# Pooling mixer inside the input projection, key and value rows turned and stored inside prompt attention

**Profile.** The page is one execution under the profiler, slowest core; times in us unless marked ns, Lnnn a source line. Parts: engine busy times, 40 slices in busy tenths (PEclk is TensorE's granted clock), DMA queues, the critical chain, the costliest instruction groups (busy, mean ns, idle before and its releaser), DMA issues. The chain is left out here.

```text
span 2886.1 us, 35447 instructions
## 1 busy us (share of the span) xinstructions
PE 2491.1 (86%) x13616; PEld 2092.3 (72%) x13616; DVE 1517.5 (53%) x3449; ACT 732.3 (25%) x1801; POOL 437.6 (15%) x534
## 2 busy tenths in 40 slices
PE   6957466799999869999989987788999997699997
PEld 4634223579999758999967663365799996699996
DVE  1043222277885697555313563534788757945552
ACT  2134244123332272111021121102233315611111
POOL 1000575001112201212001120000011121021110
PEclk9976677899999999999989987799999999999998
DMA  7655686237889916999623204313488896199992
GB/s 284 234 194 187 212 286 212 109 148 289 340 338 398 426 45 281 426 426 426 261 94 119 90 1 160 146 59 147 163 323 345 352 425 259 70 425 425 424 423 100
DMA packets 103528, 726.86 MB, mean 252 GB/s; under 512 B 13298, under 2 KB 15929, under 8 KB 25409
## 3 DMA queue, kind: packets, MB, share of 16 engines
q1 hardware_dynamic: 56257, 405.82, 35.6%
q0 software_dynamic: 47104, 318.79, 28.1%
HBM read 711.43 MB, written 13.18 MB: 251 GB/s over the span
## 5 line engine op out<-in xcount | busy, mean ns | idle before, releaser
L2109 PE MATMUL exp_ps<-hT,exp_w 128*128 128x192 f32 x4096 | 677.6, 329 | 30.0 <-ACT expin_big L2163 17.1
L2109 PEld LDWEIGHTS exp_ps<-hT,exp_w 128*128 128x128 f32 x4096 | 672.3, 192 | 35.2 <-DMA exp_w<-in_peer_ud_dram 14.4
L2145 PE MATMUL exp_ps<-expin_big,exp_w 128*128 128x192 f32 x4096 | 670.0, 326 | 0.9 <-DMA exp_w<-in_peer_vd_dram 0.6
L2145 PEld LDWEIGHTS exp_ps<-expin_big,exp_w 128*128 128x128 f32 x4096 | 665.1, 190 | 6.1 <-DMA exp_w<-in_peer_vd_dram 5.0
L1998 POOL DMA_INDIRECT expin_uv<-in_peer_uv_dram,expin_expert x256 | 254.8, 995 | 1736.8 <-DVE expin_otok L2018 1315.6
L2004 DVE CUSTOM_DVE_ANT_0 expin_uv<-expin_uv,expin_htok 128x1024 f32<-128x1024 f32 x256 | 313.1, 1224 | 387.2 <-DMA expin_uv<-in_peer_uv_dram,expin_expert 385.9
L2018 DVE SCALAR_TENSOR_TENSOR expin_otok<-expin_uv,expin_ws,expin_otok 128x1024 f32<-128x1024 f32 x256 | 327.7, 1280 | 9.6 <-ACT expin_ws L2013 9.4
L2009 ACT ACTIVATE expin_acts<-expin_dots 128x1 f32<-128x1 f32 x256 | 51.4, 201 | 732.6 <-DVE expin_dots L2004 732.6
L2132 PE MATMUL exp_psw<-hT 128*128 128x128 f32 x768 | 117.9, 304 | 75.5 <-DVE hT L2219 42.6
L356 PE MATMUL ssd_in_ps<-hT,ssd_in_w 128*128 128x320 f32 x640 | 174.2, 436 | 0.0
L356 PE MATMUL peer_q_ps<-hT,expin_big 128*128 128x320 f32 x512 | 146.4, 445 | 26.9 <-DMA expin_big<-in_peer_wq_pk_dram 26.9
(11 more groups left out here) (375 smaller groups left out, 2555.7 us busy)
## 6 DMA issues: line engine op xcount, KB each, us to landing
exp_w<-in_peer_ud_dram SPq DMA_DIRECT2D x128, 1024.0 KB, 7.7
exp_w<-in_peer_vd_dram SPq DMA_DIRECT2D x128, 1024.0 KB, 9.7
norm_w<-in_ada_pk_dram SPq DMA_DIRECT2D x12, 2048.0 KB, 8.4
attp_w<-in_ada_pk_dram SPq DMA_DIRECT2D x12, 2048.0 KB, 8.3
ssd_in_w<-in_ssd_w_in_pk_dram SPq DMA_DIRECT2D x20, 1024.0 KB, 4.8
expin_big<-in_peer_wq_pk_dram SPq DMA_DIRECT2D x16, 1024.0 KB, 4.9
ab_in_w<-in_ab_w_in_pk_dram SPq DMA_DIRECT2D x10, 1024.0 KB, 10.3
state_h<-in_state_ssmT_dram SPq DMA_DIRECT2D x8, 1024.0 KB, 4.8
```

What stands on the lines that cost most here:

```text
L2109: ins = pe.matmul(ps[j % 6][:, 0:TD], wt[n % STREAM][:, u * D + c * P:u * D + (c + 1) * P], m.hT[:, c, 0:TD], start=(c == 0), stop=(c == K ...
L2145: ins = pe.matmul(acc[c // 2][:, (c % 2) * TD:(c % 2 + 1) * TD], wt[n % STREAM][:, u * D + c * P:u * D + (c + 1) * P], chunk[:, j, :], sta ...
```

**Old kernel.**

- time, median of 3: 2882.57 us
- span of the profiled execution: 2886.1 us
- PE busy over the span: 2491.1 us (86%)
- DVE / ACT / POOL busy: 1517.5 / 732.3 / 437.6 us
- granted TensorE clock over the span: 0.92

**Task.**

```python
D_A = D_MODEL // 4                      # 256 columns, 4 groups of 64, windows 2/4/8/16
def mixer_ab(h, start_pos, pool_buf, past_k, past_v, w_in, w_out, pool_w, pool_scale, sb_bias):
    proj = h @ w_in                     # h (T, 1024), w_in (1024, 2560)
    a = proj[..., :D_A]
    q, k, v = jnp.split(proj[..., D_A:], 3, axis=-1)    # 12 heads of 64 each
    ya, new_buf = pool_mixer(a, pool_buf, start_pos, pool_w, pool_scale)
    yb = stick_breaking(q, k_all, v_all, q_pos, k_pos, sb_bias)
    y = jnp.concatenate([ya, yb], axis=-1) @ w_out
    return y, k, v, new_buf             # k, v and the last 15 rows of a are outputs

def pool_mixer(a, buf, start_pos, pool_w, pool_scale):
    raw = jnp.concatenate([buf.astype(a.dtype), a], axis=1)
    ...
        means.append((hi[..., sl] - lo) / cnt)          # trailing window of w rows
    ...
    diff = (mean - full[:, POOL_BUF:]...).astype(a.dtype)
    y = jnp.einsum('btgc,gcd->btgd', diff, pool_w).reshape(bsz, t, D_A) * pool_scale
    return y, raw[:, -POOL_BUF:]
```

**Change tried.** The pooling stage is gone. Its mixer is now made inside the input projection by a class `Pooling`: loads after the second weight block, VectorE steps between the additions of conditioning rows, and the two products after the last two blocks, both through the one bank of the norm. The key, value and pooling rows are turned, copied and stored inside prompt attention by a class `Rows`: two groups for each pair of heads, through three slots of SBUF and two banks, the stores issued after the weight loads of the next pair. The body of the stage that is dropped is left out of the diff.

```diff
--- before.py
+++ after.py
@@ -365,11 +365,18 @@
         ps = [[s.bank(f"ps{i}{j}") for j in range(2)] for i in range(2)]
         taken = s.sem("taken")
         rest = [(i, k) for i in range(2, Ada.STEPS) for k in range(2)]
+        pool_mix = Pooling(s, m, a, norm)
         with nc.Block() as block:
+            @block.gpsimd
+            def _(pool):
+                pool_mix.count(pool)
+
             @block.sync
             def _(sp):
                 for i in range(w.blocks):
                     w.load(sp, i)
+                    if i == 1:
+                        pool_mix.loads(sp)
                     if i < len(rest):
                         ada.load(sp, *rest[i])
 
@@ -384,6 +391,10 @@
                         ada.make(pe, *rest[i - 1])
                     if 2 <= i <= len(rest) + 1:
                         ada.turn(pe, *rest[i - 2])
+                    if i == 1:
+                        pool_mix.turn(pe)
+                    if i >= w.blocks - 2:
+                        pool_mix.mix(pe, i - w.blocks + 2)
 
             @block.scalar
             def _(act):
@@ -394,11 +405,29 @@
                         act.copy(m.proj[:, i * 2 + j, :], ps[i % 2][j][:, 0:T]).then_inc(taken, 1)
                     if 1 <= i <= len(rest):
                         ada.copy(act, *rest[i - 1])
+                    if i >= w.blocks - 2:
+                        pool_mix.scale(act, i - w.blocks + 2)
 
             @block.vector
             def _(dve):
                 norm.modulate_sample(dve)
-                for x in rest:
+                pool_mix.clear(dve)
+                pool_mix.fill(dve, taken)
+                ada.add(dve, *rest[0])
+                pool_mix.window(dve, 0)
+                pool_mix.window(dve, 1)
+                ada.add(dve, *rest[1])
+                pool_mix.window(dve, 2)
+                pool_mix.window(dve, 3)
+                ada.add(dve, *rest[2])
+                pool_mix.counts(dve)
+                ada.add(dve, *rest[3])
+                pool_mix.differences(dve, 0)
+                pool_mix.differences(dve, 1)
+                ada.add(dve, *rest[4])
+                pool_mix.differences(dve, 2)
+                pool_mix.differences(dve, 3)
+                for x in rest[5:]:
                     ada.add(dve, *x)
                 ada.scale(dve, 4, 112)
 
@@ -571,135 +600,178 @@
                 ada.scale(dve, 1, 96)
 
 
-def stage_pool(nc, m, a):
...
+class Pooling:
+
+
+    def __init__(self, s, m, a, norm):
+        self.m, self.a, self.ps = m, a, norm.pss
+        self.buf = s.sb("pool_buf", [NSEQ * NBUF, D_A])
+        self.full_p = s.sb("full_p", [P, 2, NBUF + TP])
+        self.full_s = s.sb("full_s", [P, 2, NSEQ, NBUF + SQ])
+        self.sum_p = [s.sb(f"sum_p{i}", [P, 2, NBUF + TP]) for i in range(4)]
+        self.sum_s = [s.sb(f"sum_s{i}", [P, 2, NSEQ, NBUF + SQ]) for i in range(4)]
+        self.icnt = s.sb("icnt", [P, 2, TP])
+        self.diff = s.sb("diff", [P, 2, T])
+        self.pw = s.sb("pool_w", [P, 2, P])
+        self.loaded = s.sem("pool_loaded")
+        self.cleared = s.sem("pool_w_cleared")
+        self.counted = s.sem("count_written")
+        self.bturned = s.sem("buf_turned")
+        self.differ = s.sem("diff_ready")
+        self.mixed = s.sem("pool_mixed")
+        self.scaled = s.sem("pool_scaled")
+        self.vecd = Count(s.sem("pool_step"))
+
+    def loads(self, sp):
+        sp.wait_ge(self.cleared, 1)
+        sp.dma_start(self.buf[:], self.a["state_pool"].rearrange("n b i d -> (n b i) d")).then_inc(self.loaded, 16)
+        for g in range(4):
+            o = 64 * (g % 2)
+            sp.dma_start(self.pw[o:o + 64, g // 2, o:o + 64], self.a["pool_w"][0, g]).then_inc(self.loaded, 16)
+
+    def count(self, pool):
+        pool.iota(self.icnt[:], pattern=[[0, 2], [1, TP]], base=1, channel_multiplier=0,
+                  allow_small_or_imprecise_dtypes=True).then_inc(self.counted, 1)
+
+    def turn(self, pe):
+        pe.wait_ge(self.loaded, 16 * 5)
+        for q in range(2):
+            ins = pe.transpose(self.ps[:, q * 128:q * 128 + 120], self.buf[:, q * P:(q + 1) * P], self.m.ident[0:120, 0:120])
+        ins.then_inc(self.bturned, 1)
+
+    def mix(self, pe, q):
+        pe.wait_ge(self.differ, 1)
+        if q:
+            pe.wait_ge(self.scaled, q)
+        pe.matmul(self.ps[:, 0:T], self.pw[:, q, :], self.diff[:, q, :], start=True, stop=True).then_inc(self.mixed, 1)
+
+    def scale(self, act, q):
+        act.wait_ge(self.mixed, q + 1)
+        act.mul(self.m.yT[:, q, :], self.ps[:, 0:T], self.m.vcol[:, 136 + q:137 + q]).then_inc(self.scaled, 1)
+
+    def clear(self, dve):
+        dve.memset(self.pw[:], 0.0).then_inc(self.cleared, 1)
+
+    def fill(self, dve, taken):
+        link = chained(dve, self.vecd)
+        pr = self.m.proj
+        dve.wait_ge(taken, 2)
+        link(dve.memset(self.full_p[:, :, 0:NBUF], 0.0))
+        link(dve.tensor_copy(self.full_p[:, :, NBUF:], pr[:, 0:2, 0:TP]))
+        link(dve.tensor_copy(self.full_s[:, :, :, NBUF:], pr[:, 0:2, TP:T].rearrange("p c (b j) -> p c b j", j=SQ)))
+        dve.wait_ge(self.bturned, 1)
+        for q in range(2):
+            link(dve.tensor_copy(self.full_s[:, q, :, 0:NBUF], self.ps[:, q * 128:q * 128 + 120].rearrange("p (b i) -> p b i", i=NBUF)))
+
+    def window(self, dve, lvl):
+        link = chained(dve, self.vecd)
+        by = 1 << lvl
+        at, lo = by - 1, 2 * by - 1
+        src_p, src_s = (self.sum_p[lvl - 1], self.sum_s[lvl - 1]) if lvl else (self.full_p, self.full_s)
+        link(dve.tensor_tensor(self.sum_p[lvl][:, :, lo:], src_p[:, :, lo:], src_p[:, :, at:NBUF + TP - by], ALU.add))
+        link(dve.tensor_tensor(self.sum_s[lvl][:, :, :, lo:], src_s[:, :, :, lo:], src_s[:, :, :, at:NBUF + SQ - by], ALU.add))
+
+    def counts(self, dve):
+        link = chained(dve, self.vecd)
+        dve.wait_ge(self.counted, 1)
+        for g in range(4):
+            o, q, w = 64 * (g % 2), g // 2, 2 << g
+            link(dve.tensor_scalar(self.icnt[o:o + 64, q, :], self.icnt[o:o + 64, q, :], float(w), None, ALU.min))
+        link(dve.reciprocal(self.icnt[:], self.icnt[:]))
+
+    def differences(self, dve, g):
+        link = chained(dve, self.vecd)
+        pr, diff = self.m.proj, self.diff
+        o, q, w = 64 * (g % 2), g // 2, 2 << g
+        rows = slice(o, o + 64)
+        link(dve.tensor_tensor(diff[rows, q, 0:TP], self.sum_p[g][rows, q, NBUF:], self.icnt[rows, q, :], ALU.mult))
+        link(dve.tensor_tensor(diff[rows, q, 0:TP], diff[rows, q, 0:TP], pr[rows, q, 0:TP], ALU.subtract))
+        link(dve.scalar_tensor_tensor(out=diff[rows, q, TP:T].rearrange("p (b j) -> p b j", j=SQ),
+                                      in0=self.sum_s[g][rows, q, :, NBUF:], scalar=1.0 / w,
+                                      in1=pr[rows, q, TP:T].rearrange("p (b j) -> p b j", j=SQ),
+                                      op0=ALU.mult, op1=ALU.subtract))
+        if g == 3:
+            dve.nop().then_inc(self.differ, 1)
+
+
+class Rows:
+
+
+    SLOTS = 3
+
+    def __init__(self, s, m, a):
+        self.m, self.a = m, a
+        self.groups = [(t, c) for t in range(3) for c in range(8, 20, 4)]
+        self.n = len(self.groups) + 2
+        self.kv = [s.sb(f"kv{k}", [P, 512]) for k in range(self.SLOTS)]
+        self.arow = s.sb("arow", [P, 2, D_A])
+        self.ps = [s.bank(f"psk{k}") for k in range(2)]
+        self.turned = s.sem("rows_turned")
+        self.kept = s.sem("rows_kept")
+        self.stored = [s.sem(f"rows_stored{k}") for k in range(self.SLOTS)]
+        self.counts = [0] * self.SLOTS
+        self.astored = s.sem("pool_rows_stored")
+
+    def parts(self, g):
+
+        t, c0 = self.groups[g]
+        if c0 == 8:
+            return t, [("k", 0, 0, 512)]
+        if c0 == 12:
+            return t, [("k", 512, 0, 256), ("v", 0, 256, 256)]
+        return t, [("v", 256, 0, 512)]
+
+    def landed(self, g):
+
+        return 16 * sum(len(self.parts(k)[1]) for k in range(g % self.SLOTS, g, self.SLOTS))
+
+    def turn(self, pe, g):
+        if g >= 2:
+            pe.wait_ge(self.kept, g - 1)
+        if g < 9:
+            t, c0 = self.groups[g]
+            chunks = range(c0, c0 + 4)
+        else:
+            t, chunks = g - 8, range(2)
+        t0, n = TILES[t]
+        for q, c in enumerate(chunks):
+            ins = pe.transpose(self.ps[g % 2][0:n, q * P:(q + 1) * P], self.m.proj[:, c, t0:t0 + n], self.m.ident[:])
+        ins.then_inc(self.turned, 1)
+
+    def keep(self, act, g):
+        act.wait_ge(self.turned, g + 1)
+        if g < 9:
+            n = TILES[self.groups[g][0]][1]
+            if g >= self.SLOTS:
+                act.wait_ge(self.stored[g % self.SLOTS], self.landed(g))
+            act.copy(self.kv[g % self.SLOTS][0:n, :], self.ps[g % 2][0:n, :]).then_inc(self.kept, 1)
+        else:
+            n = TILES[g - 8][1]
+            act.copy(self.arow[0:n, g - 9, :], self.ps[g % 2][0:n, 0:D_A]).then_inc(self.kept, 1)
+
```

(51 more changed lines are left out.)

**Effect.** The edit saved 1.1% of the run time.

The changed kernel takes 2852.99 us, the median of four runs (2850.71 to 2855.36), against 2884.48 us before on the same chip: 31.5 us less, a ratio of 0.9887 with a 95% interval of 0.9872 to 0.9902. The profiled execution has a span of 2850.5 us (2886.1 before).

What follows compares the result with a forecast made beforehand. The prediction took latencies in series, in stages separated by barriers, to bound the kernel, not one busy engine. It summed 24.3 - 3.5 = 20.8 us saved, 2882.6 - 20.8 = 2861.8 us, with 2856 to 2868 us 8 times in 10.

Steps and rivals of the forecast that it cites:

- The pooling stage lies alone between two barriers and all of its 24.3 us go: Between input projection and prompt attention: the separate stage, on VectorE's chain, disappears whole, saving 24.3 us.
- 3.5 us come back in the projection: Input projection: TensorE's mixing products (2.5 us), last scaling (0.5 us) and two transposes (0.4 us) lengthen it, 3.5 us taken back.
- The two products: End of the input projection: TensorE's two mixing products show in full, 2.5 us together.
- 20 us of VectorE work: Input projection: the added VectorE work is spread over 110 us in which that engine is nearly idle, so free.
- The row work hides in attention: Prompt attention, each pair: eight transposes (0.9 us) and two copies (1.0 us) fit into waits of 3.3 and 1.64 us.
- Attention keeps its length, and the clock may move either way: Prompt attention: no term in the sum; the granted clock may move either way and gives the range most of its width.
- pairs of 18.8 to 20.3 us: Prompt attention: each pair of heads lasts 18.8 to 20.3 us, by the granted clock.
- The way to the other side, stores queued behind the loads: Prompt attention: stores queue behind 2 MB loads, copies wait for slots, five pairs lose some 5 us each; 2887 us, slower 0.03.

**Why the prediction was right in its direction and too small.**

The measured outcome is 31.5 us less (2884.48 to 2852.99 us). The prediction said 20.8 us less, 2862 us, with a range of 2856 to 2868 us that didn't reach the measured time. The main cause of the gain is the pooling stage that is gone, about 23 us of it. The 10.7 us that the prediction lacked are 8.4 us of attention, which it had put at nothing, 1.8 us that the projection did not take back, and a rest of 0.5 us within the noise.

- **The pooling stage lies alone between two barriers and all of its 24.3 us go: right, and the main cause.** Projection and pooling stage took 136.2 us before and 113.6 us after. With the mixer put back in a stage of its own and everything else as changed, that stretch was 138.0 us again and the kernel took 2876.1 us. Of the 31.5 us, about 23 us are this.
- **3.5 us come back in the projection: mis-sized.** From its first matmul to attention's first instruction the projection takes 113.6 us, where it took 111.9 us to its last addition, so 1.7 us came back: 0.7 us up to the last addition, and 1.0 us behind it, in which the last scaling ends and one handover between stages remains. The two products were priced at 2.50 us together, from rows in which TensorE had stood idle for 15 us and its granted clock was 0.50; inside the dense projection, at 0.99, they take 1.57 us together. The prediction's 20 us of VectorE work were 14.2 us (16.07 us busy for 1.89 us), all hidden, so this did no harm.
- **The row work hides in attention: right as far as it goes.** Eight transposes took 1.09 us in a gap of over 3 us, two copies 1.08 us, and the exponential still waited 0.66 us for VectorE.
- **Attention keeps its length, and the clock may move either way: this is the step that failed.** The term was set to zero, and it is a gain. The row work alone, with the mixer in its own stage, made the kernel 8.4 us faster (4.9 to 11.5); in the profiles of before and after attention went from 124.5 us to 110.9 us as the granted clock went from 0.68 to 0.86, and TensorE did 40 instructions more in 10.8 us less busy time. The clock goes between 1.00 and 0.50 (2.4 and 1.2 GHz) inside a pair of heads: in one it still read 1.00 in 2 us without work and 0.50 when the next burst began. A pair at a mean clock of 0.62 took 21.3 us and one at 0.90 took 16.5 us. At half clock the conditioning row (3.64 us for 1.92 us) holds up the transposes of the attention weights, which costs 1.9 us of the 4.8 us; 2.2 us lie in the products behind them.
- **This could have been read before.** The prediction gave pairs of 18.8 to 20.3 us. In the trace of the kernel before the six pairs, cut at the first VectorE copy of each, take 18.6 to 22.6 us, and pairs two to five, with the same work, take 18.8, 18.6, 21.3 and 20.8 us at clocks of 0.81, 0.73, 0.62 and 0.66. The stretches of 19 and 20 us in the table of the page before cut across these pairs.
- **What raises the clock: TensorE's work in the gap, by the runs on the kernel before.** Eight unused transposes for each pair made that kernel 4.6 us faster (0.9 to 8.7), sixteen 15.0 us (9.5 to 20.2). In the profiles the clock is 0.68 in an attention with empty gaps and 0.87 in one with sixteen transposes in each. Among executions of the unchanged kernel, too, the shorter ones have the higher mean clock (correlations of -0.58, -0.77 and -0.88 in three comparisons). The Trainium skill, page "TensorE: Matmul & The Clock Gate", section "HAM oscillation — how this bites in real kernels", describes a matmul kernel in which each wait between two groups of matmuls, there for a transfer, throttles TensorE's clock again, so that the next group starts slow. The traces agree for waits on ScalarE: the clock read 0.50 as the burst behind such a wait of 3.13 us began.
- **Coming in hot from the projection: neither shown nor excluded.** With the mixer in the projection and the row work moved behind attention, the kernel gained 10.7 us (5.5 to 16.2), where the shorter projection side less the new stage would give 5.4 us. Its profile has attention at 123 us and 0.71, but it is of the slowest of six runs. With the row work in its gaps attention took 113.6 us although TensorE came into it from an idle stage, so the hot entry is not needed for most of the gain.
- **What stays open.** ScalarE's two copies, with transposes in the first pair only, gave 5.8 us (1.4 to 10.1) although the exponential behind them came where it had come (3.38 us after VectorE's addition, for 3.39 us), and doubling the transposes in the changed kernel gave nothing that shows (2853.4 us). So the share of the copies isn't explained, and how the gain of attention is split between transposes, copies and where the clock's changes happen to fall in a pair isn't settled.
- **The way to the other side, stores queued behind the loads: half seen.** The stores took about 11 us to land behind the 2 MB loads and 2 us in a stage without loads. But the first slot was wanted again only some 14 us after its store was issued, and no copy waited for one.

**What to carry to other kernels.**

A stage whose chain runs on one engine while another dense stage leaves that engine idle can be worth nearly its whole length when it is folded in: here 22.7 of 24.3 us. Price the work that moves by the clock of the place it goes to, not of the place it comes from. And where a stage is made of short bursts on TensorE, read the granted clock by pairs or steps first: if equal steps differ in length with the clock, then work added in the gaps is not neutral, it can shorten the stage.

**What the runs showed of the hardware.**

- Work that nothing uses made the kernel faster: sixteen transposes of 128 columns for each of six pairs, in gaps of some 3 us, brought the kernel 15.0 us down (9.5 to 20.2); attention was 124.5 us in one profile without them and 108.7 us in one with them.
- ScalarE copies into scratch tiles, with no TensorE work added after the first pair, came with a gain of 5.8 us (1.4 to 10.1). The rows of its pairs don't explain it.
- Stores of 256 KB issued behind two loads of 2 MB took about 11 us from issue to landing; the same stores with no loads ahead of them took 2.0 us.
- Executions of one and the same kernel spread by 0.7% here (before: 2874.8 to 2896.2 us), and their mean granted clock by 0.915 to 0.926, so one profile can't size an effect of 5 us.
